# Off-diagonal blocks in the second rwkv half-pair, and expert weights in 2 MB transfers through a ring of four places

## The diff under test

In the RWKV inversion, the products P and the turned TT of the levels, for the second half-pair (z = 1) and all but the first level, are written to the other half of the partitions than the one that they are read from; the T product then reads from there and writes back. In the experts, the ring of eight places of 1 MB becomes one of four of 2 MB. Each partition now takes two (hidden) or four (output) successive rows of the weights instead of one row out of each 128, so that its part of a transfer is one run of 16 KB; before it was one run of 8 KB (hidden) or two runs of 4 KB (output). The contraction rows are thereby permuted, and the transposes that bring gathered rows and activations into the same order read their input with a stride of 2 or 4 elements. A place is refilled when both of its halves have been used, and a half can be used when the whole place has landed.

```diff
--- before.py
+++ after.py
@@ -881,6 +881,10 @@
     def tokens(t, x):
 
         return slice(t * P + x * CH, t * P + (x + 1) * CH)
+
+    def side(z, x, b):
+
+        return rows[x if b == 2 or z == 0 else 1 - x]
 
     def cols(i, n):
 
@@ -955,10 +959,10 @@
                             mm = MM(o[:, c], lhs[r, c], rhs[r, c], start=True, stop=True)
                         end(mm)
 
-                def turned(key, src):
+                def turned(key, src, to):
                     o = begin(key)
                     for t, x in chunks:
-                        mm = MM(o[rows[x], cols(t, CH)], src[rows[x], cols(t, CH)], m.ident_c[rows[x], :],
+                        mm = MM(o[to(x), cols(t, CH)], src[rows[x], cols(t, CH)], m.ident_c[rows[x], :],
                                 start=True, stop=True)
                     end(mm)
 
@@ -966,13 +970,13 @@
                     for z in range(2):
                         if b > 2:
                             wait_taken(pe, ("T", p, b // 2, z))
-                            turned(("TT", p, b // 2, z), Tm[:, z, :])
+                            turned(("TT", p, b // 2, z), Tm[:, z, :], lambda x: side(z, x, b))
                         else:
                             wait_taken(pe, ("L", p, z))
                         o = begin(("P", p, b, z))
                         first = firsts(Tm[:, z, :], b)
                         for t, x in chunks:
-                            mm = MM(o[rows[x], cols(t, HALF // 2)], LT[rows[x], z, cols(t, CH)], first[rows[x], t, :, :],
+                            mm = MM(o[side(z, x, b), cols(t, HALF // 2)], LT[rows[x], z, cols(t, CH)], first[rows[x], t, :, :],
                                     start=True, stop=True)
                         end(mm)
                     for z in range(2):
@@ -983,12 +987,13 @@
                             wait_taken(pe, ("TT", p, b // 2, z))
                         o = begin(("T", p, b, z))
                         for t, x in chunks:
-                            mm = MM(o[rows[x], cols(t, HALF // 2)], TT[rows[x], z, cols(t, CH)],
-                                    Pm[rows[x], z, cols(t, HALF // 2)], start=True, stop=True)
+                            r = side(z, x, b)
+                            mm = MM(o[rows[x], cols(t, HALF // 2)], TT[r, z, cols(t, CH)], Pm[r, z, cols(t, HALF // 2)],
+                                    start=True, stop=True)
                         end(mm)
                 for z in range(2):
                     wait_taken(pe, ("T", p, LEVELS[-1], z))
-                    turned(("TT", p, LEVELS[-1], z), Tm[:, z, :])
+                    turned(("TT", p, LEVELS[-1], z), Tm[:, z, :], lambda x: rows[x])
                 tc = [slice(t * P, (t + 1) * P) for t in range(NT)]
                 hc = rows
                 o = begin(("W1", p))
@@ -1382,9 +1387,10 @@
     bias_in, dch, pch = sem("bias_loaded"), sem("route_dve_step"), sem("route_pool_step")
     vals_ok, tab_up = sem("table_values_ready"), sem("tables_up")
     first_ok = sem("first_expert_known")
-    m.raw_in = [sem(f"weights_loaded{k}") for k in range(8)]
+    m.raw_in = [sem(f"weights_loaded{i}") for i in range(4)]
     m.raw8 = m.raw[:, :].rearrange("p (k n) -> p k n", k=8)
-    m.gu_dram = A["exp_w_gu"][0].rearrange("e (k p) n -> e p k n", p=P)
+    m.gu_dram = A["exp_w_gu"][0].rearrange("e (i p q) n -> e p i (q n)", p=P, q=2)
+    m.raw4 = m.raw[:, :].rearrange("p (i n) -> p i n", i=4)
     n2row, n2_in = w[:, 6656:7680], sem("norm2_row_loaded")
     xn_ok, m.xn_stored = sem("xn_ready"), sem("xn_stored")
     xn_dram = m.xn_rows.rearrange("(t p) d -> p t d", p=P)
@@ -1402,8 +1408,8 @@
                 sp.dma_start(xn_dram[:, t, :], xh3[:, t, :]).then_inc(m.xn_stored, 16)
             sp.wait_ge(first_ok, 1)
             e0 = sp.value_load(first[0:1, 0:1].bitcast(I32), min_val=0, max_val=NE - 1)
-            for k in range(KD):
-                sp.dma_start(m.raw8[:, k, :], m.gu_dram[bass.ds(e0, 1), :, k, :].squeeze(0)).then_inc(m.raw_in[k], 16)
+            for i in range(4):
+                sp.dma_start(m.raw4[:, i, :], m.gu_dram[bass.ds(e0, 1), :, i, :].squeeze(0)).then_inc(m.raw_in[i], 16)
 
         @block.gpsimd
         def _(pool):
@@ -1641,7 +1647,8 @@
     rowsA, rowsB = m.con[:, 3 * P:3 * P + D], m.rows_b
     gates = m.con[:, 2 * P:2 * P + 2]
     ids, sids = (m.con[:, 2 * P + i:2 * P + i + 2].bitcast(I32) for i in (8, 12))
-    dn_dram = A["exp_w_down"][0].rearrange("e (k p) n -> e p k n", p=P)
+    dn_dram = A["exp_w_down"][0].rearrange("e (i p q) n -> e p i (q n)", p=P, q=4)
+    raw4 = m.raw4
     out3 = out[0].rearrange("(t p) d -> p t d", p=P)
     half_rows, half_y = (x.rearrange("t (h d) -> (t h) d", h=2) for x in (m.xn_rows, m.y_rows))
     y_dram = m.y_rows.rearrange("(k t p) d -> p t k d", k=TOPE, t=NT)
@@ -1670,14 +1677,16 @@
     turn, free = sem("gather_turn"), sem("out_rows_free")
     nblocks = dict(min_val=7, max_val=NE - 1)
 
-    def gu(e, s):
-        return m.gu_dram[bass.ds(e, 1), :, s, :].squeeze(0)
-
-    def dn(e, s):
-        return dn_dram[bass.ds(e, 1), :, 2 * s:2 * s + 2, :].squeeze(0)
-
-    def pair(j):
-        return raw8[:, j, :].rearrange("p (k n) -> p k n", k=2)
+    def gu(e, i):
+        return m.gu_dram[bass.ds(e, 1), :, i, :].squeeze(0)
+
+    def dn(e, i):
+        return dn_dram[bass.ds(e, 1), :, i, :].squeeze(0)
+
+    def every(x, step, k):
+
+        at = (k // step) * step * P + k % step
+        return x[:, at:at + step * (P - 1) + 1:step]
 
     with nc.Block() as block:
         @block.sync
@@ -1689,27 +1698,27 @@
 
                 eA = sp.value_load(m.eint[0:1, bass.ds(b, 1)], min_val=0, max_val=NE - 1)
                 eB = sp.value_load(m.eint[0:1, bass.ds(b + NIT, 1)], min_val=0, max_val=NE - 1)
-                for j in range(8):
-                    sp.wait_ge(hi_ok, at + (j + 1))
-                    sp.wait_ge(lo_ok, at + (j + 1))
-                    sp.dma_start(raw8[:, j, :], gu(eB, j)).then_inc(m.raw_in[j], 16)
-                for j in range(4):
-                    sp.wait_ge(b_used, at + (j + 1))
-                    sp.dma_start(pair(j), dn(eA, j)).then_inc(m.raw_in[j], 16)
-                for j in range(4, 8):
-                    sp.wait_ge(b_used, at + (j + 1))
-                    sp.dma_start(pair(j), dn(eB, j - 4)).then_inc(m.raw_in[j], 16)
+                for i in range(4):
+                    sp.wait_ge(hi_ok, at + (2 * i + 2))
+                    sp.wait_ge(lo_ok, at + (2 * i + 2))
+                    sp.dma_start(raw4[:, i, :], gu(eB, i)).then_inc(m.raw_in[i], 16)
+                for i in range(2):
+                    sp.wait_ge(b_used, at + (2 * i + 2))
+                    sp.dma_start(raw4[:, i, :], dn(eA, i)).then_inc(m.raw_in[i], 16)
+                for i in range(2, 4):
+                    sp.wait_ge(b_used, at + (2 * i + 2))
+                    sp.dma_start(raw4[:, i, :], dn(eB, i - 2)).then_inc(m.raw_in[i], 16)
 
             with sp.Fori(0, last) as b:
                 rest(b, b * NS)
                 eN = sp.value_load(m.eint[0:1, bass.ds(b + 1, 1)], min_val=0, max_val=NE - 1)
-                for j in range(4):
-                    sp.wait_ge(hi_ok, b * NS + (8 + j + 1))
-                    sp.wait_ge(lo_ok, b * NS + (8 + j + 1))
-                    sp.dma_start(raw8[:, j, :], gu(eN, j)).then_inc(m.raw_in[j], 16)
-                for j in range(4, 8):
-                    sp.wait_ge(b_used, b * NS + (8 + j - 4 + 1))
-                    sp.dma_start(raw8[:, j, :], gu(eN, j)).then_inc(m.raw_in[j], 16)
+                for i in range(2):
+                    sp.wait_ge(hi_ok, b * NS + (8 + 2 * i + 2))
+                    sp.wait_ge(lo_ok, b * NS + (8 + 2 * i + 2))
+                    sp.dma_start(raw4[:, i, :], gu(eN, i)).then_inc(m.raw_in[i], 16)
+                for i in range(2, 4):
+                    sp.wait_ge(b_used, b * NS + (8 + 2 * (i - 2) + 2))
+                    sp.dma_start(raw4[:, i, :], gu(eN, i)).then_inc(m.raw_in[i], 16)
             rest(last, last * NS)
             sp.wait_ge(scatA, last * 16 + 16)
             sp.wait_ge(scatB, last * 16 + 16)
@@ -1777,26 +1786,26 @@
                 for i in range(2):
                     for q in range(4):
                         mm = nc.tensor.transpose(bank[4 + i][:, q * P:(q + 1) * P],
-                                                 rowsA[:, (4 * i + q) * P:(4 * i + q + 1) * P], ident)
+                                                 every(rowsA, 2, 4 * i + q), ident)
                     mm.then_inc(xA_up, 1)
 
             def turn_small_rows(before):
                 pe.wait_ge(rowsB_in, before * 16 + 16)
                 for q in range(4):
-                    mm = nc.tensor.transpose(bank[3][:, q * P:(q + 1) * P], rowsB[:, q * P:(q + 1) * P], ident)
+                    mm = nc.tensor.transpose(bank[3][:, q * P:(q + 1) * P], every(rowsB, 2, q), ident)
                 mm.then_inc(xB_up, 1)
 
             def turn_activation(i, before):
```

(10 more changed lines are left out.)

## The computation

```python
# rwkv7_time_mix: per head, a (64 x 64) state over 512 steps
def step(S, inp):
    r_t, w_t, k_t, v_t, kk_t, a_t = inp
    sa = jnp.einsum("bhij,bhj->bhi", S, kk_t)
    S = (S * w_t[:, :, None, :]
         - sa[..., None] * (kk_t * a_t)[:, :, None, :]
         + v_t[..., None] * k_t[:, :, None, :])
    return S, jnp.einsum("bhij,bhj->bhi", S, r_t)
...
# moe_ffn: rows grouped by expert, w_gu (32, 1024, 2048), w_dn (32, 1024, 1024)
def expert_block(args):
    xblk, e = args
    hgu = xblk @ w_gu[e] + b_gu[e]
    glu = jnp.minimum(hgu[:, :D_FF_EXPERT], SWIGLU_LIMIT)
    lin = jnp.clip(hgu[:, D_FF_EXPERT:], -SWIGLU_LIMIT, SWIGLU_LIMIT)
    act = (lin + 1.0) * glu * jax.nn.sigmoid(SWIGLU_ALPHA * glu)
    return act @ w_dn[e] + b_dn[e]
```

## Where the time went without the edit

| | |
|---|---|
| time, median of 3 | 1767.73 us (1764.65 to 1770.22) |
| the profiled execution's own time | 1770.48 us, span 1768.7 us |
| PE busy | 1594.6 us, 90% |
| DVE busy | 1003.4 us, 57% |
| ACT busy | 662.2 us, 37% |
| moved by DMA | 455.75 MB, mean 258 GB/s over the span |

### One profiled run, no edit

How to read it: one execution, slowest core, us unless ns; L and a number is a source line. 1 busy time by engine, 2 the same in 40 slices (tenths; PEclk the granted TensorE clock), 3 DMA queues, 4 the chain that set the end, 5 groups by cost and what they waited for, 6 DMA issues and landing times. The chain is left out here.

```text
span 1768.7 us, 25911 instructions
## 1 busy us (share of the span) xinstructions
PE 1594.6 (90%) x9765; PEld 1034.5 (58%) x9765; DVE 1003.4 (57%) x1335; ACT 662.2 (37%) x760; POOL 284.1 (16%) x243
## 2 busy tenths in 40 slices
PE   5999989889999973899999999999999999999991
PEld 4886855378975333564565565556556456456550
DVE  3469954565422345675665666566556466566564
ACT  3333342522210111453454445246245345444530
POOL 3001200201010240120221121121122022112110
PEclk8988965878765985999999999999999999999996
DMA  3312100000020114799999999999999999999996
GB/s 125 96 49 71 36 0 1 6 2 3 3 97 1 42 48 193 291 418 415 416 420 404 414 417 404 414 403 408 415 412 408 396 415 408 415 413 411 399 367 250
DMA packets 102528, 455.75 MB, mean 258 GB/s; under 512 B 13365, under 2 KB 27758, under 8 KB 69602
## 3 DMA queue, kind: packets, MB, share of 16 engines
q1 hardware_dynamic: 94144, 437.99, 61.9%
q0 software_dynamic: 7392, 16.79, 2.5%
q10 hardware_dynamic: 930, 0.10, 0.0%
HBM read 447.23 MB, written 16.78 MB: 262 GB/s over the span
## 5 line engine op out<-in xcount | busy, mean ns | idle before, releaser
L1978 DVE TENSOR_TENSOR weights_lo<-weights_raw,weights_hi 128x2048 fp32r<-128x2048 f32 x192 | 430.5, 2288 | 155.4 <-ACT weights_hi L1905 153.6
L1905 ACT ACTIVATE weights_hi<-weights_raw 128x2048 fp32r<-128x2048 f32 x192 | 358.0, 1906 | 92.7 <-DMA weights_raw<-in_exp_w_down 40.2
L1805 PE MATMUL bank<-weights_hi,gathered_parts 128*128 128x512 f32 x1024 | 256.5, 393 | 3.0 <-DVE gathered_parts L1985 3.0
L1825 PE MATMUL bank<-weights_raw,gathered_small 128*64 128x512 f32 x1024 | 230.3, 597 | 0.0
L1805 PEld LDWEIGHTS bank<-weights_hi,gathered_parts 128*128 128x128 f32 x1024 | 191.8, 189 | 52.2 <-issue 9.4
L1747 POOL TENSOR_TENSOR small<-small 128x1 f32<-128x1 f32 x48 | 58.6, 1220 | 825.3 <-DVE out_rows L2074 588.3
L1805 PE MATMUL bank<-weights_hi,activation_parts 128*128 128x512 f32 x512 | 140.8, 420 | 26.5 <-ACT weights_hi L1905 26.3
L1825 PEld LDWEIGHTS bank<-weights_raw,gathered_small 128*64 128x64 f32 x1024 | 69.2, 137 | 130.9 <-issue 130.9
L1805 PE MATMUL bank<-weights_lo,gathered_parts 128*128 128x512 f32 x512 | 137.1, 390 | 0.0
L1805 PEld LDWEIGHTS bank<-weights_hi,activation_parts 128*128 128x128 f32 x512 | 95.9, 197 | 61.2 <-ACT weights_hi L1905 38.9
L1825 PE MATMUL bank<-weights_raw,activation_small 128*64 128x512 f32 x512 | 120.4, 602 | 0.0
(11 more groups left out here) (414 smaller groups left out, 2326.1 us busy)
## 6 DMA issues: line engine op xcount, KB each, us to landing
weights_raw<-in_exp_w_gu SPq DMA_DIRECT2D x256, 1024.0 KB, 13.0
weights_raw<-in_exp_w_down SPq DMA_DIRECT2D x128, 1024.0 KB, 13.6
ring<-in_w_in SPq DMA_DIRECT2D x13, 1024.0 KB, 5.1
weights_raw<-y_rows SPq DMA_DIRECT2D x16, 512.0 KB, 10.1
ring<-in_w_out SPq DMA_DIRECT2D x1, 4096.0 KB, 14.2
h<-in_x SPq DMA_DIRECT2D x4, 512.0 KB, 5.3
xn_rows<-xh SPq DMA_DIRECT2D x4, 512.0 KB, 2.9
out<-h SPq DMA_DIRECT2D x4, 512.0 KB, 5.6
```

Of the source, the lines that this page charges most:

```text
L1805: mm = MM(o[:, :], stationary, w[:, q, c0 + j * 512:c0 + (j + 1) * 512], start=first, stop=False)
L1825: mm = MM(o[SB * i:SB * (i + 1), :], stationary, w[:, 512 * i:512 * (i + 1)], start=first, stop=False)
L1905: C(w_hi[:, s % 4, :], raw8[:, j, :], ACT.Copy).then_inc(hi_ok, 1)
L1978: V.tensor_tensor(w_lo[:, s % 4, :], raw8[:, j, :], w_hi[:, s % 4, :].bitcast(F32), ALU.subtract).then_inc(lo_ok, 1)
```

## Timing with the edit

Change in run time: +0.54%.

The changed kernel took 1777.05 us, median of 16 runs (1770.21 to 1782.53), beside 1766.84 us for the kernel before: ratio 1.0054, 95% interval 1.004 to 1.0068. It is slower by some 10 us.

The account below looks back on a forecast made before the run. The prediction took the expert loop as bound by the DMA engines, with TensorE nearly full. Its sum was 1767.7 - 32 (longer runs) + 13 (late landings) + 2.5 (first place) = 1751 us, 8 times in 10 between 1718 and 1788.

Parts of the forecast that it names:

- longer DMA runs: Expert weight stream: runs of 16 KB reach about 435 GB/s, saving 2.0 us per iteration, 32 us over 16.
- coarser waiting: Split step 8 of the expert loop: whole-place landings up to 2.5 us later, a third charged, 0.8 us per iteration, 13 us.
- the first load: First expert's first place: waiting for the whole place costs 2.5 us once.
- the RWKV part: RWKV levels: put at zero, as a group of 16 takes 0.85 us with 64 or 32 columns.
- case for the other side: Expert loop: rate doesn't rise, late landings cost 2.5 us each iteration, 40 us, for 1808 us; slower by over 0.3%: 0.28.
- The strided transposes: Transposes in the experts: may cost TensorE a little beside 1.09 us for eight; no term in the sum.
- TensorE has nearly no idle time outside the output stage: Expert loop: TensorE nearly full, so a faster stream gives back at most some 4 us per iteration, 64 us in all.
- The forecast's terms for the experts: Expert loop: minus 32 us for longer runs, plus 13 us for late landings, plus 2.5 us for the first place.

## Looking back

### Why the prediction was wrong

The forecast was 1751 us, faster; the kernel took 1777 us, slower by 0.54%. It had four terms: longer DMA runs minus 32 us, coarser waiting plus 13 us, the first load plus 2.5 us, the RWKV part nothing.

**The main cause: with places of 2 MB both waits are coarse at once, and the refills in the output stage come too late.** The forecast charged a third of the 2.5 us of a late landing in each iteration, "as the queue stays full". This is the step that failed: the queue doesn't stay full, and the late refill had no term at all. With 2 MB places the refill of the second place of the ring, for the next iteration's first weights, left SyncE only when the low part of the last split step was done, 17.5 us after the output stage's first split began, and the first refill after 9.85 us instead of 4.46. Around the second one the DMA engines fell to shares of 0.64 and 0.80, 156 and 287 GB/s, where the kernel before carried 418 and 422. The proof is one edit: with these two places alone refilled in halves of 1 MB (and the first load of all likewise), and everything else of the change kept, whole-place landings too, the kernel took 1757.6 us, 20 us less than the changed one. That is the whole of what the experts' part had cost: with the RWKV part alone the kernel takes 1759.6 us.

**The two waits multiply.** In the kernel before, refilling in pairs alone cost 6 us and waiting for both landings of a pair alone cost 4 us; both together cost 29 us (ratio 1.0166), with transfers still of 1 MB. TensorE stood still 56.6 us in the loop of that kernel, 36.6 us in that of the kernel before. A reading that the traces bear out, though no run proves it by itself: the two form a loop. A late landing holds up the output stage's first split (3.96 us of waiting instead of 2.50 in the changed kernel), that holds up the refill, the refill leaves the queue empty, and the next landings are late again. Each wait alone finds slack in the 8 MB of the ring; together they use it up. The forecast priced the landing and never the refill, and put 13 us where 29 were measured, or 27 with transfers of 2 MB of the old rows. Its case for the other side, a late landing that comes back whole in each iteration for 40 us, isn't what happened either: landings alone cost 4 us.

**The longer runs were worth 7 us net, not 32.** The direction was right and the term mis-sized. With 2 MB transfers of the old 8 KB and 4 KB runs the changed kernel took 1786.3 us, beside 1777.05 us (ratios to before 1.0093 and 1.0054, 7 us apart). The rate in busy windows did rise near the output weights, from 409 and 412 GB/s to 426 and 438. But a rate read in a busy window becomes time only while nothing else holds the loop: over the whole loop the changed kernel moved 396 GB/s, less than the 403 of the kernel before, since its queue stood empty more often (a mean DMA share of 0.97 instead of 0.99). That the faster stream itself empties the queue sooner is likely and not shown. The Trainium skill, in "DMA: Bandwidth & Descriptors", section "Where 436 GB/s comes from", puts the ceiling of the 16 ports at 435.2 GB/s; the two busy windows lie near it, the one at 438 slightly above.

**The strided transposes, put at nothing, cost TensorE some 7 us.** They came with the long runs, since the rows lie in another order. One transpose takes a median of 283 ns instead of 273, but that figure hides the spacing: a group of eight takes 1.22 us instead of 1.09, a group of four mostly 0.75 instead of 0.66. An iteration has one group of eight and four of four, some 0.43 us, which is 7 us for 16 iterations: an estimate from these rows, as no run has the stride alone. The kernel with the old rows reads straight, so the 7 us by which the long runs won already have this cost taken off, and the runs alone may have been worth twice as much.

**The clock.** Cut in 16 equal parts, the loop of the kernel before has 7 in which TensorE's mean granted clock was below 1.00; the changed kernel has 11, and the one with halves in the output stage, in its quickest execution, 2. It falls to the lower level (0.50, 1.2 GHz) in the output stage, after TensorE has stood still for the high part of the next weights, 1.85 us in the iteration of the changed kernel looked at here. But it also stayed at 1.00 after such waits in the kernel with both waits in pairs. Together with the strided transposes the clock makes up the 13.7 us by which TensorE's busy time in the loop grew; how much of it is the change and how much one execution's chance is open.

**The RWKV part gained 10 to 11 us, not nothing.** The forecast read from two groups of 16 that took 0.85 us each, one with 64 columns and one with 32, that something other than the blocks' positions sets the pace. Within a group that was so: the first groups after the change are issued 0.85 us apart as well. But it doesn't follow for two groups in a row. With the second half-pair in the other two quadrants of the array, its loads and products start in turns with the last ones of the first half-pair. At the same clock of 0.50 (1.2 GHz) four groups took 2.67 us instead of 3.41. That is 0.74 us a level; for four levels of four pairs it would be 12 us, an estimate from the two stretches that stands beside the 10 to 11 us measured with this part alone. The clock over the levels also differed in places between the executions, and at full clock a group took 0.46 us in the trace of the RWKV part alone, with VectorE ending some of the waits, so the gain isn't the same in every level. The Trainium skill, in "TensorEngine Tiling (Array Packing)", section "Key Properties", says that different tiles can load weights and multiply in parallel; the trace agrees, with 2.67 us instead of 3.41, where the order of issue brings different tiles next to each other.

**The first load.** Its 2.5 us weren't seen: TensorE's wait before the first product with expert weights was 3.11 us instead of 3.05. The forecast was right that TensorE has nearly no idle time outside the output stage.

**The sum, and some luck.** Minus 11 us for RWKV, plus 29 for the two coarse waits, minus 7 for the long runs with their strided transposes makes plus 11; the measured difference was 10. The forecast's terms for the experts came to minus 16.5 us, where plus 20 was measured. That 1777 us still lies within the stated 1718 to 1788 us is luck in part: without the RWKV gain, which the forecast didn't expect, it would have been some 1787 us, at the very edge.

### What to carry to other kernels

When transfers through a ring are made larger, price both ends: when the whole place has landed, and when the whole place is free for the next refill. The two build on each other, so neither alone (6 us, 4 us) tells what they cost together (29 us). Before a coarser ring, look for the stage where places come free most slowly, and keep small refills there; the long runs can stay elsewhere. And price what the new layout asks of other engines: here some 7 us of strided reads, about as much as the long runs won net.

### What was not expected of the hardware

- Matmuls and weight loads of 64x64 blocks in opposite quadrants run in turns across two groups that follow each other: 2.67 us instead of 3.41 for four groups at 1.2 GHz.
- Transposes that read float32 with a stride of two or four elements look hardly slower one by one, 283 ns instead of 273, but a group of eight takes 1.22 us instead of 1.09.
- Doubling the run per partition to 16 KB, and from 4 KB fourfold, took the queue's rate in busy windows near the output weights from some 410 to 426 and 438 GB/s, yet only 7 us, net of the strided transposes, from a kernel of 1786 us.
